# Down projection of an encoder's FFN: twelve of 22 row tiles moved from plain products to 2 by 2 blocks of seven products

## What was changed

The down projection of pairs 2 to 7 (row tiles 4 to 15) is done with seven block products too. A block takes three pairs at once (2, 3, 4, then 5, 6, 7): its inner dimension is three tiles deep, and it makes two output tiles, so four such blocks ("down quads") for each group of three pairs. A down quad is 7 x 3 x 3 = 63 matmuls. The other row tiles stay with plain units: a chunk of 4 (pairs 0 and 1), now right after pair 2, and the chunk of 6 (pairs 8 to 10) at the end. The order in a layer is the table `FF_FLOW`.

For the down quads each pair needs seven operands of 128x320 in place of two tiles of 128x640: three quarters as they are (A11, A22, A12) and four sums of quarters (S3, S1, S2, S4). DVE forms the sums (`block_summed`), ACT rounds all seven (`block_high_made`), POOL forms the rests of A11, A22 and A12, DVE those of S3, S2, S1 and S4 (`block_low`, `late_lows`). DVE adds the results to x in six instructions for each down quad, two of which read a copy in SBUF. POOL forms the rests of four weight operands of a down quad (products 0, 3, 4, 6), DVE those of the three others. For pair 2, which plain units follow, all this comes at its end; for pairs 3 to 7 part of it moves into the quad behind.

```diff
-FF_CHUNKS = (8, 8, 6)
+FF_FLOW = (("pair", 2), ("units", 0, 4), ("pair", 3), ("pair", 4), ("downs", (2, 3, 4)),
+           ("pair", 5), ("pair", 6), ("pair", 7), ("downs", (5, 6, 7)),
+           ("pair", 8), ("pair", 9), ("pair", 10), ("units", 16, 6))
+SPLIT_PAIRS = (2, 3, 4, 5, 6, 7)
+POOL_OPS = {"gate": (0, 3, 6), "up": (0, 3, 6), "down": (0, 3, 4, 6)}
...
 # POOL
+                def block_low(pair, name):
+                    src = fb[0][:, halves[0][1]] if name == A11 else fb[1][:, halves[name == A22][1]]
+                    eng.wait_ge(block_high.sem, block_high.at(l, block_count(pair, name, HIGHS)))
+                    eng.tensor_tensor(f_lo[pair, name][:, :], src, f_hi[pair, name][:, :].bitcast(F32), ALU.subtract)\
+                       .then_inc(block_pool.sem, 1)
                 for n, op in enumerate(FF_OPS):
-                    if op.summed is None:
+                    for pair in SPLIT_PAIRS:
+                        up = GATE_UP[pair, "up"]
+                        if n == up.n + 10:
+                            block_low(pair, A11)
+                            block_low(pair, A22)
+                        if n == up.n + (11 if up.after is not None and up.after.kind == "down" else 13):
+                            block_low(pair, A12)
+                    if op.pool:
                         src, hi, lo = ff_operand(n)
                         eng.wait_ge(op_high.sem, op_high.at(l, n + 1))
...
 # TensorE
+                def block_product(v, i, dst, name, fresh):
+                    tiles, wh, wl = weights(v.n + i)
+                    for k in range(tiles):
+                        if v.kind == "down":
+                            hi, lo = f_hi[v.pairs[k], name][:, :], f_lo[v.pairs[k], name][:, :]
+                            if v.out == 0 and name in POOL_LOWS:
+                                eng.wait_ge(block_pool.sem, block_pool.at(l, block_count(v.pairs[k], name, POOL_LOWS)))
+                            elif v.out == 0:
+                                eng.wait_ge(block_dve.sem, block_dve.at(l, block_count(v.pairs[k], name, DVE_LOWS)))
...
 # ACT, in quad
                     copied(QX, QY)
                     cast(n + 5)
+                    if follows:
+                        block_high_made(b.pair, A12)
                     done(1)
...
                     copied(QW, QZ)
                     cast(n + 6)
+                    if follows:
+                        block_high_made(b.pair, S1)
+                        block_high_made(b.pair, S4)
...
                     cast(n + 9)
+                    if split:
+                        block_high_made(v.pair, A11)
                     done(5)
...
                     cast(n + 10)
+                    if split:
+                        block_high_made(v.pair, A22)
+                        block_high_made(v.pair, S3)
                     done(6)
...
                     cast(n + 11)
-                    if up:
+                    if split:
+                        block_high_made(v.pair, S2)
...
 # DVE, in quad
-                    if more:
-                        weight_sums(q + 1, False)
-                    sum_low(n + 5)
-                    if more:
-                        weight_sums(q + 1, True)
+                    next_sums(v, False)
+                    operand_low(n + 5)
+                    late_lows(v)
+                    next_sums(v, True)
...
+                        if split:
+                            block_summed(pair, S3)
+                            block_summed(pair, S1)
+                            block_summed(pair, S2)
                         done(6)
                         eng.tensor_tensor(fb[1][:, lo_half], gb[1][:, lo_half], QV, ALU.mult).then_inc(ff_value.sem, 1)
-                    if more:
-                        sum_low(n + 11)
-                    if up:
+                        if split:
+                            block_low(pair, S3)
+                            block_summed(pair, S4)
+                    next_low(v, n + 11)
+                    if split:
+                        block_low(pair, S2)
```

More of the change, by code:

```diff
@@ L133, in _ff_operands, with __init__, add @@
+class Quad:
+    def __init__(self, kind, n, index, nk, pair=None, out=None, pairs=None):
+        self.kind, self.n, self.index, self.nk = kind, n, index, nk
+        self.pair, self.out, self.pairs = pair, out, pairs
+        self.g = self.units = 0
+        self.before = self.after = None
 def _ff_operands():
     ops, loads, quads, units = [], [], [], []
[L136 to L141, removed]
-        else:
-            sums += 1
-        ops.append(Operand(load, part, cols, summed, plain if summed is None else sums))
+    pool = dve = 0
+    def add(load, start, cols, by_pool, summed=None, quad=None):
+        nonlocal pool, dve
+        if by_pool:
+            pool += 1
+            loads[load].pool = pool
+        else:
+            dve += 1
+            loads[load].dve = dve
+        ops.append(Operand(load, start, cols, summed, by_pool, pool if by_pool else dve, quad))
@@ L146, in unit @@
     def unit(tiles):
-        r = len(loads)
+        loads.append(Load(tiles, 1))
         units.append(len(ops))
[L149 to L182, removed]
+        first = min(4, (tiles + 1) // 2) if tiles < 6 else 4
+        add(len(loads) - 1, 0, first * P, True)
@@ new lines, in unit, with quad @@
+        add(len(loads) - 1, first * P, (tiles - first) * P, True)
+    def quad(q):
+        a, cols = len(loads), q.nk * P
+        loads.extend([Load(q.nk, 2), Load(q.nk, 2)])
+        quads.append(q)
+        for i, (load, start, summed) in enumerate(((a, 0, None), (a + 1, HW, F_SUM3), (a, 0, F_SUM2), (a + 1, 0, None),
+                                                   (a, HW, F_SUM1), (a + 1, 0, F_SUM4), (a + 1, HW, None))):
+            add(load, start, cols, i in POOL_OPS[q.kind], summed, q)
@@ new lines, in _ff_operands @@
+    for _ in range(4 * PLAIN):
+        unit(KT)
+    q = d = 0
+    last, units_since = None, len(units)
+    for step in FF_FLOW:
+        new = []
+        if step[0] == "pair":
+            for k, kind in enumerate(("gate", "up")):
+                new.append(Quad(kind, len(ops) + 7 * k, q, 4, pair=step[1]))
+                q += 1
+        elif step[0] == "downs":
+            for i in range(KT // 2):
+                new.append(Quad("down", len(ops) + 7 * i, d, len(step[1]), out=i, pairs=step[1]))
+                d += 1
+        else:
+            for _ in range(KT):
+                unit(step[2])
+            units_since = len(units)
+        for v in new:
+            v.g, v.before, v.units = len(quads), last, units_since
+            if last is not None and not units_since:
+                last.after = v
+            last, units_since = v, 0
+            quad(v)
@@ new lines, in next_low, with late_lows, quad @@
+                def next_low(v, n):
+                    if v.after is not None:
+                        operand_low(n)
+                def late_lows(v):
+                    b = v.before
+                    if b is not None and not v.units and b.kind == "up" and b.pair in SPLIT_PAIRS:
+                        block_low(b.pair, S1)
+                        block_low(b.pair, S4)
+                def quad(v):
+                    n, q, pair, up = v.n, v.index, v.pair, v.kind == "up"
+                    split = up and pair in SPLIT_PAIRS
```

457 lines of the change are left out of this document (302 added, 155 removed).

## The program it belongs to

```python
def swiglu(h, wg, wu, wd):
    return (jax.nn.silu(h @ wg) * (h @ wu)) @ wd
...
        xp = xp + swiglu(rmsnorm(xp, norm_ffn[l]), w_ff_gate[l], w_ff_up[l], w_ff_down[l])
        xs = xs + swiglu(rmsnorm(xs, norm_ffn[l]), w_ff_gate[l], w_ff_up[l], w_ff_down[l])
```

## Baseline

| what | value |
|---|---|
| median of 3 runs | 2314.57 us (2314.09 to 2315.56) |
| the profiled execution's own time | 2312.65 us |
| its span, first to last instruction | 2310.9 us |
| TensorE busy in the span | 2262.2 us, 98% |
| DVE, ACT, POOL busy | 1305.1, 847.1, 988.0 us |
| mean granted TensorE clock | 0.997 |

### One profiled run, no edit

The page is one execution under the profiler, slowest core; times in us unless marked ns, Lnnn a source line. Parts: engine busy times, 40 slices in busy tenths (PEclk is TensorE's granted clock), DMA queues, the critical chain, the costliest instruction groups (busy, mean ns, idle before and its releaser), DMA issues.

```text
span 2310.9 us, 39749 instructions
## 1 busy us (share of the span) xinstructions
PE 2262.2 (98%) x15086; PEld 2178.7 (94%) x15086; DVE 1305.1 (56%) x2330; ACT 847.1 (37%) x1650; POOL 988.0 (43%) x992
## 2 busy tenths in 40 slices
PE   8999999999999999999999999999999999999997
PEld 7998998888999999999999999978889999999997
DVE  7998553334226935727589975433332477275374
ACT  4115233444213534525420152334442245254352
POOL 5554454222564342333465445532326643333231
PEclk9999999999999999999999999999999999999998
DMA  5351121111223222322244411211112322223121
GB/s 193 104 175 62 51 73 55 37 40 35 91 100 97 68 92 65 96 70 84 65 137 149 122 56 57 70 51 37 38 42 92 109 87 83 72 84 100 65 86 61
DMA packets 70565, 187.87 MB, mean 81 GB/s; under 512 B 19824, under 2 KB 22480, under 8 KB 69392
## 3 DMA queue, kind: packets, MB, share of 16 engines
q1 hardware_dynamic: 62608, 165.64, 22.7%
q10 hardware_dynamic: 7808, 20.16, 2.6%
HBM read 173.47 MB, written 14.14 MB: 81 GB/s over the span
## 4 chain that ended last, share of the span: by engine, by line
PE 81%; DVE 16%; issue 2%; ACT 1%; DMA 0%; SPq 0%; DVEq 0%; ACTq 0%
PE gemm L712 37%; PE gemm L1182 16%; PE gemm L1172 13%; DVE side L1959 7%; PE side L1182 3%; PE side L1172 2%; PE side L1055 2%; PE side L1035 1%; PE side L818 1%; PE side L986 1%; PE side L1042 1%; DVE prod L1868 1%; DVE h_lo L1822 1%; DVE act L2298 1%; DVE act_lo L2308 1%
## 5 line engine op out<-in xcount | busy, mean ns | idle before, releaser
L685 POOL TENSOR_TENSOR ring_lo<-w_raw,ring_hi 128x512 fp32r<-128x512 f32 x236 | 319.5, 1357 | 552.4 <-ACT ring_hi L1648 552.4
L666 POOL CAST w_hi<-w_raw 128x384 fp32r<-128x384 f32 x376 | 222.8, 593 | 711.4 <-PE gemm L712 667.3
L668 POOL TENSOR_TENSOR w_lo<-w_raw,w_hi 128x384 fp32r<-128x384 f32 x376 | 450.1, 1197 | 30.1
L712 PE MATMUL gemm<-h_hi,w_hi 128*128 128x320 f32 x1616 | 405.9, 332 | 5.0 <-DVE h_lo L1822 3.8
L712 PE MATMUL gemm<-h_hi,w_lo 128*128 128x320 f32 x1616 | 368.9, 309 | 0.0
L712 PE MATMUL gemm<-h_lo,w_hi 128*128 128x320 f32 x1616 | 368.4, 309 | 0.0
L712 PEld LDWEIGHTS gemm<-h_hi,w_hi 128*128 128x128 f32 x1616 | 274.1, 189 | 36.6 <-issue 17.2
L712 PEld LDWEIGHTS gemm<-h_hi,w_lo 128*128 128x128 f32 x1616 | 270.5, 188 | 0.0
L712 PEld LDWEIGHTS gemm<-h_lo,w_hi 128*128 128x128 f32 x1616 | 270.5, 188 | 0.0
L1182 PE MATMUL gemm<-act_hi,ring_hi 128*128 128x320 f32 x864 | 267.2, 309 | 1.1 <-DVE prod L2285 1.1
L1182 PE MATMUL gemm<-act_hi,ring_lo 128*128 128x320 f32 x864 | 267.0, 309 | 0.0
(11 more groups left out here) (330 smaller groups left out, 4387.9 us busy)
## 6 DMA issues: line engine op xcount, KB each, us to landing
w_raw<-in_ws_ff SPq DMA_DIRECT2D x120, 512.0 KB, 3.4
w_raw<-in_ws_gate SPq DMA_DIRECT2D x64, 512.0 KB, 3.4
w_raw<-in_ws_in SPq DMA_DIRECT2D x44, 512.0 KB, 3.5
w_raw<-in_ws_proj SPq DMA_DIRECT2D x64, 256.0 KB, 2.6
w_raw<-in_ws_out SPq DMA_DIRECT2D x16, 512.0 KB, 3.4
w_raw<-in_ws_fd SPq DMA_DIRECT2D x16, 384.0 KB, 3.1
x_park<-x ACTq DMA_DIRECT2D x2, 2560.0 KB, 12.4
x<-x_park ACTq DMA_DIRECT2D x4, 1280.0 KB, 5.9
```

What stands on the lines that cost most here:

```text
L666: eng.tensor_copy(w_hi[s][:, cols], w_raw[s][:, cols]).then_inc(w_high.sem, 1)
L668: eng.tensor_tensor(w_lo[s][:, cols], w_raw[s][:, cols], w_hi[s][:, cols].bitcast(F32), ALU.subtract).then_inc(w_split.sem, 1)
L685: eng.tensor_tensor(lo, src, hi.bitcast(F32), ALU.subtract).then_inc(lo_plain.sem, 1)
L712: mm = eng.matmul(dst[:, hf, 0:HALF], w, r[k][:, cols] if r in (xu_hi, xu_lo) else r[:, k, cols], start=first and k == 0 and part == 0, st ...
```

## Expected

TensorE, busy 2262.2 of 2310.9 us, was taken as the bound. 13.0 + 15.8 - 21.1 = +7.7 us on 2312.65 gave 2320.3, and a median 1.9 higher 2322; eight in ten: 2303 to 2332.

## On the chip

About level: a run takes 0.41% more time than it did.

| kernel | median | ratio to before (95%) | FFN, both layers |
|---|---|---|---|
| before | 2314.6 us (2312.0 to 2317.3) | 1 | 871.9 us |
| after | 2323.1 us (2321.4 to 2327.3) | 1.0041 (1.0030 to 1.0051) | 879.2 us |

The changed kernel is 8.5 us slower; 2322 was forecast. "FFN" is the time from the first plain matmul of a layer's FFN to its last, as the trace's rows on that line of the code give it; a layer goes from 436.0 to 439.6 us. The profiled execution of the changed kernel took 2322.0 us, its span has grown by 9.2, 7.3 of them in the two FFNs. The other 1.9 lie in stretches that the change does not touch, and no term of the prediction stands for them; such differences stand between all executions told of here (the first FFN starts at 717.4 to 721.0 us).

A forecast was written before the change was run, and what follows sets the result against it.

The forecast's parts named there:

- What goes: Down projections: 72 fewer matmuls a layer, 144 in all, at 146.7 ns each, save 21.1 us if TensorE stays the bound.
- Quad to gate quad: Gate quads behind pairs 3, 5, 6: TensorE 2.16 us late before product 5; six places give 13.0 us.
- The first wait: Gate quad, ahead of product 2: TensorE waits 0.8 us after ACT's late copy QX to QY, within the 2.16 us.
- Quad to down quad: First down quads behind pairs 4 and 7: TensorE 3.95 us late in all; four places give 15.8 us.
- Turns: DVE's two-operand SBUF instructions and POOL's operations alternate, not overlap; without turns a place costs 0 to 0.2 us, time 2294.
- Inside the down quads: DVE's and POOL's work within down quads: nothing is late; operand 5's rest comes at about 3.4 of 6.6 us.
- pair 2: Plain units follow: added DVE work ends at 17, the first result must be fetched by 19.4.
- loads: Weight traffic: 384 KB per 4.6 us asks no more than 512 KB per 6.2.
- shorter units: Units of 3.52 us leave room for DVE's two additions (0.9); otherwise 16 units cost at most 0.9 each.
- The lag: Rival: first down quad's delay passes to later quads, 1.3 us at each of ten places, 2335 us; chance 0.07.
- The upper bounds: Slowest cases: 2335 us with one more POOL turn or handed-on delay at ten places; 2340 with a falling clock.
- the clock: Rival: TensorE's clock falls for one product of 1.76 us at each place, +17.6 us, 2340; chance 0.03.

The follow-up runs named there:

- between_and_late: Changed kernel with a gate quad placed before each group's down quads, and quarter rests plus roundings of sums moved late into gate quads: 2294.5 us, ratio 0.9915.
- copy_first: Changed kernel with only ACT's order altered behind pairs 3, 5, 6: roundings of S3 and S2 after the gate quad's copy of product 0; 2334.8 us, ratio 1.0085.
- lows_first: Changed kernel with DVE's rest of operand n+5 and late rests of S1 and S4 ahead of the next quad's three sums: 2315.8 us, ratio 1.0004.
- thin_pool: Changed kernel with only POOL's three rests of a pair cut to 8 of 320 columns: 2308.9 us, ratio 0.9978.
- pool_late: Changed kernel with POOL's three rests of 320 moved late into the gate quad behind pairs 3, 5, 6: 2314.0 us, ratio 1.0000.
- late_rests: Changed kernel with all seven rests and the roundings of sums moved late into the gate quad behind pairs 3, 5, 6: 2312.4 us, ratio 0.9993.
- hold_before_4th: between_and_late with TensorE made to wait for operand 5's rest before product 3 instead of product 5, in ten gate quads: 2323.8 us, ratio 1.0034.

## Looking back

### Why the prediction was right

The time and its working held, step by step. That the median came within 1.1 us is partly luck: the profiled execution grew by 9.4 us where 7.7 were summed, 7.3 of them in the FFNs, and the median lies 1.1 above it, not 1.9.

- *What goes*: 21.1 us were forecast. Before and between_and_late, both without waits at these places, differ by 871.9 - 850.8 = 21.1 in the two FFNs.
- *Quad to gate quad*: 2.16 us were counted, 2.05 measured. POOL's rest of A11 ran 10.23 to 11.13 after the up quad's start (counted 10.24 to 11.12), a POOL rest of 320 took 0.88 as estimated, ACT's copy QX to QY ended at 16.19 (16.29), the rest of t4 at 22.86 (22.93). The first wait was 0.67 in place of 0.8, and it was within the second, as copy_first showed: taken away, it came back there. This is ACT in order of time, rounding of S2 and the copy, against the earlier trace rows:
```profile
857.55 0.47 ACT L1824 ACTIVATE f_block_hi<-f_block 128x320 fp32r<-128x320 f32 x1
857.92 0.42 ACT L1803 ACTIVATE gemm<-gemm 128x320 f32<-128x320 f32 x1
```
- *Quad to down quad*: 3.95 us counted, 4.03 measured, in three pieces: 1.59 (counted 1.69), 0.44 and 2.00. The view of waits puts the 0.44 down to no one. It stands ahead of product 4, whose weights POOL has to split, and POOL's row tells who it must be: that rest ends at 888.14, and TensorE goes on at 888.21. The count has this rest (operand 4 at 19.15, 19.29 measured) and no wait for it. That changes nothing in the sum, which follows from when S1's rest is ready (22.08 counted; TensorE goes on at 22.25, 891.10 less the up quad's start at 868.85). That S1's rest is late because `late_lows` stands behind operand 5's rest is shown by lows_first: there the wait for it is gone.
```profile
886.81 1.33 POOL L766 TENSOR_TENSOR ring_lo<-w_raw,ring_hi 128x384 fp32r<-128x384 f32 x1
```
- *Turns*: thin_pool and pool_late took away or moved POOL's rests of quarters, which no TensorE instruction waits for there, and 1.3 to 1.4 us a place went. That the cost is turn by turn stays a reading of the rows, no run takes it apart further.
- *Inside the down quads, pair 2, loads, shorter units*: no wait shows there, as costed. The lag was not handed on.
- *The upper bounds*: in the profiled execution of the changed kernel no clock fell. Here the prediction was right with a wrong reason, and so by luck. It set the clock aside because a wait of 2.9 us and a stretch at a granted clock of 1.00 stand together in the earlier trace rows. The two do not belong together. That wait stands at 2295.86, behind the last FFN, where TensorE has little to do, and 2.5 us behind its end the granted clock falls (0.59 in the mean of the 2 us from 2298). In the stretch from 390 to 590 the longest wait is 2.38 us (weight loads that waited in the kernel before, then the stretch behind each):
```profile
397.80 0.84 PEld L986 LDWEIGHTS side<-cq,w_uq 128*128 128x128 f32 x4 [2.38 <-DVE q_head L2181]
...
2295.86 1.19 PEld L731 LDWEIGHTS side<-ones,gate 128*128 128x128 f32 x10 [2.90 <-DVE gate L1842]
```
```profile
398.00:400.00 2.00, 2.00 (x11) 1.68 (x11) 0.55 (x2) 0.00 (x0) 0.00 (x0) 1.00 0.00 0
...
2298.00:2300.00 2.00, 1.60 (x3) 0.99 (x4) 0.68 (x2) 0.00 (x0) 0.00 (x0) 0.59 0.00 0
```
So the rows before allowed no more than "2.38 us can pass without a fall". Nor was 2.1 the longest single wait of the count: at a down place its own numbers leave 3.95 - 1.69 = 2.26. And copy_first, with the same work and waits of 2.3 us, lost 10.9 us to the clock. The changed kernel's longest waits, 2.00 us at four down places, are of the size at which it happens: the same waits were followed by a fall at one of four in late_rests, two of four in pool_late, three of four in copy_first. Whether it happens in other executions of the changed kernel is not shown. Its slowest, 2327.3 us, has the lowest mean clock of the six (0.993 against up to 0.996), but the kernel before, which has no such waits, spreads as far (0.994 to 0.997).

### What to carry to other kernels

A saving on the bound engine is worth what the others can do ahead of its next deadline: here DVE idled enough in the mean, and moving the same work behind the deadline, with one quad put in between, turned +8.5 us into -20. Count, for each new instruction, which deadline it stands ahead of, and what the neighbour engine is doing at that very time. Where waits can't be avoided, keep them short and apart: behind one wait of 2.3 us the clock fell at four of six places, at some 1.6 us each, behind two of 0.67 and 1.39 at none. That rests on this pair of kernels; in three pieces of 1.59, 0.44 and 2.00 us it fell at some down places.

### What the runs showed of the hardware

- In the FFNs the granted clock of TensorE falls from 1.00 to 0.50 behind a wait of 2.0 to 2.6 us, or in its last 0.3 us, at some places and not at others. A fall costs 1.2 to 1.7 us (2.4 for two in pool_late, 6.2 for four in hold_before_4th, 10.9 for seven in copy_first), 2.0 with the waits of 4 us (17.9 for nine). There, no wait of up to 1.4 us was followed by one. The Trainium skill, page "TensorE: Matmul & The Clock Gate", section "Part 1: The HAM clock gate (the "warmup" mystery)", says that the chip judges the engine's activity in a window that runs on freely, whatever the kernel does; that equal waits end differently (2.38 us, with a fall and without) agrees with that. In the profiled executions it was the same two of three gate places in both layers, in copy_first as in hold_before_4th; no run moves one wait in time and leaves the rest, so what sets these apart is not shown.
- POOL's work can set the end of a program though TensorE does not wait for that work: POOL's rests of quarters cost 1.3 us a place through DVE, though neither engine is seen to wait for the other's semaphore there. In the rows a DVE instruction with two operands in SBUF waits out POOL's operation (0.48 alone, 1.46 behind the end of POOL's 1.54).
